# A fused transformer program: the order of dense and gathered experts in its mixture-of-experts stage

**Profiler page.** One profiled execution on the slowest core, in us unless ns is written; L12 is line 12 of the kernel. 1 busy time (PEld: TensorE's weight loads), 2 busy tenths in 40 slices (PEclk: granted clock), 3 DMA queues, 4 the chain that ended last, 5 costly groups with the idle time before them and its releaser, 6 DMA issues.

```text
span 2655.3 us, 45241 instructions
## 1 busy us (share of the span) xinstructions
PE 2617.9 (99%) x18380; PEld 2330.2 (88%) x18380; DVE 1802.4 (68%) x2201; ACT 1418.5 (53%) x1882; POOL 142.5 (5%) x229
## 2 busy tenths in 40 slices
PE   9999999999999999999999999999999999999999
PEld 8899989788898888889988888889988888889887
DVE  6676788766657666679757666666566676666765
ACT  6555567544555455458435455453445454455544
POOL 4000000100000000001210000000100000000000
PEclk9999999999999999999999999999999999999999
DMA  7187899655545555544215556555456555554553
GB/s 219 45 282 252 276 323 352 210 190 180 175 139 191 190 175 199 190 142 144 98 34 192 190 175 209 190 180 192 139 172 205 190 183 190 190 167 143 185 190 124
DMA packets 366196, 491.82 MB, mean 185 GB/s; under 512 B 12337, under 2 KB 321169, under 8 KB 366033
## 3 DMA queue, kind: packets, MB, share of 16 engines
q1 hardware_dynamic: 363008, 480.37, 54.6%
q0 software_dynamic: 2576, 7.97, 1.0%
q10 hardware_dynamic: 448, 1.12, 0.1%
HBM read 488.38 MB, written 1.05 MB: 184 GB/s over the span
## 4 chain that ended last, share of the span: by engine, by line
PE 91%; DVE 4%; ACT 3%; issue 1%; POOL 1%; DMA 0%; ACTq 0%; DVEq 0%; POOLq 0%
PE bank_all L368 22%; PE bank_all L367 11%; PE bank_all L347 8%; PE bank_all L349 8%; PE bank_all L348 8%; PE acc_all L347 8%; PE acc_all L349 8%; PE acc_all L348 8%; DVE w_lo L2062 1%; PE acc_all L3371 1%; PE bank_all L3379 1%; ACT w_hi L1947 1%; DVE w_lo L317 1%; PE bank_all L1846 0%; PE bank_all L1847 0%
## 5 line engine op out<-in xcount | busy, mean ns | idle before, releaser
L317 DVE TENSOR_TENSOR w_lo<-raw,w_hi 128x2048 fp32r<-128x2048 f32 x348 | 797.2, 2294 | 391.0 <-ACT w_hi L312 390.9
L312 ACT ACTIVATE w_hi<-raw 128x2048 fp32r<-128x2048 f32 x349 | 667.4, 1915 | 279.7 <-PE acc_all L349 222.5
L368 PE MATMUL bank_all<-act_both,w_hi 128*128 128x512 f32 x2560 | 654.8, 392 | 1.5 <-DVE w_lo L317 1.5
L368 PEld LDWEIGHTS bank_all<-act_both,w_hi 128*128 128x128 f32 x2560 | 465.2, 189 | 84.8 <-DVE w_lo L317 2.0
L367 PEld LDWEIGHTS bank_all<-act_both,w_lo 128*128 128x128 f32 x2560 | 349.2, 190 | 25.1
L347 PE MATMUL acc_all<-w_hi,mix_hi 128*128 128x512 f32 x920 | 360.9, 392 | 2.1 <-DVE mix_lo L3887 1.0
L349 PE MATMUL acc_all<-w_hi,mix_lo 128*128 128x512 f32 x920 | 358.5, 390 | 0.0
L348 PE MATMUL acc_all<-w_lo,mix_hi 128*128 128x512 f32 x920 | 358.1, 389 | 0.0
L367 PE MATMUL bank_all<-act_both,w_lo 128*128 128x256 f32 x2560 | 357.0, 282 | 0.0
L992 ACT ACTIVATE scratch<-bank_all 128x256 f32<-128x256 f32 x320 | 122.1, 385 | 426.4 <-PE bank_all L368 420.0
L347 PE MATMUL bank_all<-act_both,w_hi 128*128 128x256 f32 x1016 | 291.1, 286 | 5.7 <-DVEq L2201 2.1
(11 more groups left out here) (602 smaller groups left out, 3729.5 us busy)
## 6 DMA issues: line engine op xcount, KB each, us to landing
raw<-in_ffn_w_gu SPq DMA_DIRECT2D x176, 1024.0 KB, 5.1
raw<-in_ffn_w_down SPq DMA_DIRECT2D x88, 1024.0 KB, 5.0
raw<-in_ml_w_in SPq DMA_DIRECT2D x24, 1024.0 KB, 5.3
raw<-in_rt_w_in SPq DMA_DIRECT2D x24, 1024.0 KB, 5.1
raw<-in_w_up SPq DMA_DIRECT2D x20, 1024.0 KB, 6.5
raw<-in_w_down SPq DMA_DIRECT2D x19, 1024.0 KB, 5.6
raw<-in_w_gate SPq DMA_DIRECT2D x18, 1024.0 KB, 6.9
moe_raw<-in_w_gate SPq DMA_DIRECT2D x14, 1024.0 KB, 7.0
```

Of the source, the lines that this page charges most:

```text
L312: act.activation(w_hi[0:rows, slot, 0:size], raw[0:rows, slot, 0:size], ACT.Copy).then_inc(hi_made, 1)
L317: dve.tensor_tensor(w_lo[0:rows, slot, 0:size], raw[0:rows, slot, 0:size], w_hi[0:rows, slot, 0:size].bitcast(F32), ALU.subtract).then_inc ...
L368: return pe.matmul(bank[b][:, :], w_hi[:, slot, w], act_both[:, k, :], start=k == 0, stop=k == KT - 1)
```

**Starting point.**

- median of 3 runs: 2657.62 us (2657.22 to 2663.17)
- profiled execution: 2657.14 us, its span 2655.3 us
- TensorE busy: 2617.9 us (99%)
- VectorE, ScalarE busy: 1802.4 us (68%), 1418.5 us (53%)
- granted clock, mean: 0.998
- DMA over the span: 185 GB/s
- experts' first gate product: 144.44 us from the start
- one pair of a dense and a rank 3 expert, with a gather: 25.0 us

**Computes.**

```python
group_p = softmax(t @ w_group + b_group)
g_w, g_idx = top_k(group_p, 1)               # one group per token
inner_p = softmax(logits of that group)
e_w, e_idx = top_k(inner_p, 2)               # two experts of it
combine = g_w * one_hot(g_idx) * expert_w    # 256 x 4 x 8
y = 0
for g in range(4):
    hg = silu(einsum('nd,edf->nef', t, w_gate[g])) * einsum('nd,edf->nef', t, w_up[g])
    y = y + einsum('nef,efd->nd', hg * combine[:, g, :, None], w_down[g])
```

**Patch.** The order of the experts becomes dense 0, dense 1, rank 3's 0, dense 2, rank 3's 1, ..., dense 7, rank 3's 6 and 7, then ranks 1 and 2 as before. `MOE_LATE` holds steps 15 and 16, where the turn of the expert before (rank 3's) stands behind D(i-3) instead of ahead of it, on all three engines. The gathers move one step on, to the dense steps 3, 5, 7 and 9. The queue engine reads each rank's group number into a register when a panel first needs it, where it read all four ahead of the first transfer.

```diff
-        EXEC = [(r, e) for e in range(PER_GROUP) for r in (0, 3)] + [(r, e) for r in (1, 2) for e in range(PER_GROUP)]
+        EXEC = [(0, 0)] + [x for e in range(1, PER_GROUP) for x in ((0, e), (3, e - 1))] + [(3, PER_GROUP - 1)] + [(r, e) for r in (1, 2) for e in range(PER_GROUP)]
...
-        MOE_GATHER = {2 + 2 * j: g for j, g in enumerate(GATHERS[2:])}
+        MOE_GATHER = {3 + 2 * j: g for j, g in enumerate(GATHERS[2:])}
+        MOE_LATE = [i for i in range(1, EXPERTS) if EXEC[i - 1][0] == 3 and EXEC[i][0]]
...
-            MOE_ORDER += [("G", i)] + [("T", i - 1)] * (i > 0 and EXEC[i - 1][0] > 0)
+            MOE_ORDER += [("G", i)] + [("T", i - 1)] * (i > 0 and EXEC[i - 1][0] > 0 and i not in MOE_LATE)
             MOE_ORDER += ([("D0", i - 3)] * (EXEC[i - 3][0] > 0) + [("D", i - 3)]) * (i > 2)
+            MOE_ORDER += [("T", i - 1)] * (i in MOE_LATE)
...
-            first = [sp.value_load(g_id[0:1, r:r + 1], min_val=0, max_val=GROUPS - 1) * PER_GROUP for r in range(GROUPS)]
+            first = {}
             for (kind, u), p in MOE_PAN.items():
...
                 r, e = EXEC[u]
+                if r not in first:
+                    first[r] = sp.value_load(g_id[0:1, r:r + 1], min_val=0, max_val=GROUPS - 1) * PER_GROUP
...
             for i in range(EXPERTS):
                 columns("G", i)
-                if i and EXEC[i - 1][0]:
+                if i and EXEC[i - 1][0] and i not in MOE_LATE:
                     turn(i - 1)
                 if i > 2:
                     rows(i - 3)
+                if i in MOE_LATE:
+                    turn(i - 1)
                 columns("U", i)
...
-                if i:
+                if i and i not in MOE_LATE:
                     hidden_hi(i - 1)
                 ahead("G", i)
                 if i > 2:
                     ahead("D", i - 3)
                     if i - 3 in LAST_OF.values():
                         outputs(i - 3)
+                if i in MOE_LATE:
+                    hidden_hi(i - 1)
```

More of the change, by code:

```diff
@@ L2218, in dve_moe @@
                         outputs(i - 3)
+                if i in MOE_LATE:
+                    hidden_lo(i - 1)
                 product(i)
```

**Effect.** New time over old: 1.0014, so close to no change.

The changed kernel takes 2663.02 us (median of 22 runs, 2658.89 to 2667.43); the kernel before takes 2658.81 us in the runs beside them (2657.09 to 2663.17). The ratio is 1.0014, 95% interval 1.0008 to 1.0020: slower by 0.14%, some 4 us. The profiled execution took 2665.34 us, its span is 2663.5 us. The time stays within the expected band of 0.3%, but lies outside the predicted range, and the kernel got slower where it was forecast to get faster.

A forecast was written before the change was run, and what follows sets the result against it. TensorE, 99% busy, was taken to bound the expert stage and whole program. The sum 2657.6 - 2.1 (early bank wait) + 1.5 (late gap), rounded down for what later turns hide, gave 2656.6 us, range 2653 to 2660.

The forecast's parts named there:

- the expected band of 0.3%: Whole kernel: time within 0.3% of before, chance 0.94; faster or slower by more, 0.03 each.
- The late turns: Late gap: turn behind the down projection hides part of the 2.9 us of product waits; sum rounded down for it.
- The early gap: 26 us from 150 us: the 2.1 us bank wait of the second dense up product goes; a split wait remains.
- The pair's split: Late gap: three cheap panels take 5.5 us, VectorE needs about 8; 4 us of gaps against 2.48, loss 1.5.
- The reading of the numbers: Program start: late reading starts the first transfer earlier, but TensorE is busy with routing matmuls, so nothing comes of it.

The follow-up runs named there:

- the pair at the end alone: Against the changed kernel: order starts dense and gathered in turn, two dense experts mid phase one, gathered pair with late turns at the end; 2668.7 us, ratio 1.0035.

**Why the prediction was wrong.**

**The main cause.** The change is some 4 us slower because, in the two steps where the turn was put behind the down projection, VectorE returns the PSUM bank of the turned product only behind the split of the next panel, and TensorE needs that bank for the next gate product. With the late turns taken out alone, the kernel took 2658.07 us (ratio to before 0.9997) where the change takes 2663.02 (1.0014). With TensorE's late turns kept, and only ScalarE's and VectorE's reading of the turned product moved ahead of that split, it took 2659.23 us (0.9998), 3.3 us under a kernel with the change's order and late turns on the same chip (2662.49 us). The waits for a bank at the end of phase one, 2.5 us in the change, are gone in both.

**The sum, phase one of the profiled executions** (from the first expert matmul to the first scatter matmul of rank 3; 225.57 us before, 230.87 changed). The early part gains 2.06 us: the stretch from 150 us lacks 0.62 us of TensorE's time where it lacked 2.68. The new order without late turns comes out at 225.86 us, 0.29 over before, so the pair of gathered experts at the end costs about 2.35. The late turns add 3.00 us at full clock (228.86 us with late turns and the gaps filled with matmuls of a zero matrix, against 225.86). The clock adds 2.16: behind the gap it stood at 1.2 GHz, and the first gate product of rank 1 took 4.98 instead of 2.82 us. Together 5.45, against 5.30 measured. The clock's term belongs to this execution: in that of the kernel with the change's waits and the numbers read at once, half clock lasted about 3 us instead of 10, and phase one took 229.18 us, 0.32 over the one with filled gaps and 3.61 over before. The medians show 4.2 us, between 3.61 and 5.30. The clocks of the 22 executions, averaged over the whole span, run from 0.995 to 0.999, with 2659 us at 0.999 and 2666 us at 0.995.

**Outside phase one.** The two profiled spans differ by 8.2 us, and 5.30 is not all of it. Some 1.6 us arose just ahead of the first expert matmul: the products that spread the experts' weights took 5.43 us at a clock that stood at 0.50 from 140 to 142 us, against 3.83 before at full clock. In the profiled executions of the kernels with filled gaps and with the bank given back first they took 3.81 us at full clock, with the same order of work up to there, so this belongs to the execution, and not to the change.

**The early gap: right.** The prediction had the wait of 2.1 us for a bank vanish, with two dense experts first, and a wait for a split remain. The trace has 0.62 us left, at the gate product of the third dense expert.

**The pair's split: right in kind, priced low.** Three cheap panels in a row were said to run ahead of the splits, with 4 us of gaps against 2.48, a loss of 1.5. The trace has 2.80 us at the second up panel and 0.62 ahead of the down projection, and without late turns the pair cost about 2.35. The whole of the late gaps, though, is 5.93 us (0.62 + 2.80 + 0.97 + 1.54), since two waits for a bank come on top.

**The late turns: the step that failed.** The prediction took them for a gain ("hides part of the 2.9 us of waits for the product") and rounded the sum down for it. The product's waits did shrink, from 2.9 us before and 4.7 in the new order with early turns to 1.7, but TensorE then stood still until the next split was there: the up product behind these waits starts 185.47 us behind the first expert matmul with late turns, and 185.43 with early ones. What the turn's place also moves, the bank's return, was left out of the sum, although the same wait, for a bank given back behind a split, had just been used to explain the early gap. With it the late turns cost 3.00 us of phase one at full clock. A turn moved on one engine drags `hidden_hi` and `hidden_lo` with it on two others, behind a ScalarE rounding and a VectorE split.

**The clock: left out.** Every gap was priced at its own length. The gap of 2.80 us, with 0.62 us of idling and only 2.4 us of matmuls just ahead of it, was followed by some 10 us at 1.2 GHz, which cost 2.16 us there. The Trainium skill's page "TensorE: Matmul & The Clock Gate", in its part on the HAM clock gate, says that the default state is throttled and activity releases the throttle; by that rule, the trace agrees: the clock fell in the gap and came back at 341 us under continuous matmuls, and it stayed at 1.00 when the gap was filled with matmuls that change nothing. The same part of that page of the Trainium skill calls the number of slow matmuls variable from run to run; the runs here agree, with half clock lasting about 10, 7 and 3 us behind the same gap in the profiled executions of three kernels.

**The reading of the numbers: right.** Reading the group numbers late was said to be worth nothing. Read at once again, the kernel took 2662.49 us (1.0010), no different from the change.

**The range: too narrow.** It was 7 us wide around one deterministic sum, while 22 executions of the same changed kernel spread over 8.5 us, and it left no room for a wait not seen. The sum also started from 2657.6 us, the median of 3 runs; over 22 the kernel before takes 2658.81, so 1.2 us of the miss lie in the base.

**What stays open.** The cost of the clock in the medians is not isolated: filling the gaps gave 2661.74 us (1.0010), and its interval overlaps that of the change. The 2.16 us comes from one execution of each. Whether late turns with the bank given back first beat early turns is open as well: 2659.23 against 2658.07 us, on two chips, with ratios to before whose intervals overlap, and phase one 226.82 us with a fall of the clock against 225.86 without. That the clock stayed at 1.00 without late turns, where the idle time is cut in four pieces (2.24, 1.17, 0.49 and 0.81 us), is likewise one execution's.

**What to carry to other kernels.**

When a step is moved in a software pipeline, list everything that its semaphores release, the buffer that it gives back as well as the data that it makes, and price the next user of each. A wait that you hide is worth nothing if the engine would have waited then for something else; here the late turn took 3.0 us off the waits for the product, the next product started no earlier, and the bank given back late cost 3 us. Price a gap on TensorE with what its clock loses behind it, as a range: here 0.3 to 2.2 us for the same gap. Work put into the gap held the clock in the execution profiled, but no gain in the median was shown for it.

**What the runs showed of the hardware.**

A gap of 2.80 us, with 0.62 us of idling and 2.4 us of matmuls ahead of it, was followed by half clock in all four profiled executions that have it: about 10 us of it in the change, 7 with the bank given back first, 3 with the numbers read at once, and again with the pair at the end alone. Pieces of 2.24 us and less with work between were not followed by it in the execution with early turns, nor was the same gap filled with matmuls whose weights were all zero. But the kernel with the pair at the end alone dropped to 0.58 right behind a gap of 2.04 us, which the kernel before passed at full clock (2.06 us, clock 1.00): a gap of the same length cost the clock in one execution and not in another, though of two kernels.

Half clock costs only where TensorE is the last to arrive. Of the 10 us at 1.2 GHz, the part ahead of the bank wait cost nothing, and the part behind it 2.16 us; where the clock was back before that wait, phase one came out only 0.32 us over the one with filled gaps.
